# Down projections of three FFNs in seven products instead of eight, with a new memory layout

### Which function is being tuned?

```python
def swiglu(x, w_gate, w_up, w_down):
    return (jax.nn.silu(x @ w_gate) * (x @ w_up)) @ w_down

h = layer_norm(ALPHA * h + 0.5 * swiglu(h, ffa_gate, ffa_up, ffa_down), ln_a_g, ln_a_b)
z = h @ w_in + b_in
z_a = jax.nn.gelu(z[..., :2 * D_A])
y_a = chunked_sgu(z_a, w_s, b_s, ln_v_g, ln_v_b)          # u * (W_s LN(v) + b) within 128-token chunks
y_b = gated_short_conv(gate_b, gate_c, xt, conv_w)        # B * causal_conv3(C * x~)
h = layer_norm(ALPHA * h + concatenate([y_a, y_b]) @ w_out + b_out, ln_m_g, ln_m_b)
h = layer_norm(ALPHA * h + 0.5 * swiglu(h, ffc_gate, ffc_up, ffc_down), ln_c_g, ln_c_b)
```

### What was edited?

Three of the four FFNs (all but FFN a of pass 0) now have groups of 5, 4, 4, 4 and 5 pairs. The down projections of the first four groups, 17 pairs, are done as 2x2 block products in seven multiplications; the last group of 5 stays plain. One down panel is now 256 output columns wide; each of its seven products is only as many matmuls long as the group has pairs (5 or 4). It takes three copies by ScalarE from PSUM to PSUM, one from PSUM to SBUF, four sums of weight blocks and six additions into `res` by VectorE. Per pair VectorE also makes four sums of hidden tiles (`dve_h`). The memory is laid anew: the ring shrinks from 49,152 to 32,768 bytes per partition (four raw slots of 8,192), the weight sums have their own tensor `ext` with two halves, and a plain last group keeps its first down panel in `work`, two at the upper end of the ring and the fourth in `ext`. At the start of an FFN and of the mixer four tiles are begun together: the first eight of 16 steps of each of the four, then the last eight steps across all four; VectorE's order there changes too. The diff, cut to its core (the mixer's `pe_first_u` is built as `pe_first_four`):

```diff
--- before.py
+++ after.py
@@ -32,15 +32,14 @@
 
 
 NPR = F // 256
-GROUPS = {True: (6, 6, 5, 5), False: (6, 6, 5, 5)}
+GROUPS = {True: (6, 6, 5, 5), False: (5, 4, 4, 4, 5)}
 FIRST = {k: tuple(sum(v[:i]) for i in range(len(v))) for k, v in GROUPS.items()}
 STD = 2
 RAW = KD * 256 * 2
-EXT = 3 * 8 * 128 * 2
-EXT3 = 4 * 8 * 128 * 2
-RING = 3 * (RAW + EXT3)
-SCRATCH = 8192
-NSEM = 8
+RING = 4 * RAW
+EXT = 12288
+SCRATCH = 4096
+NSEM = 12
...
+WORK = 78848
+NH_RAW, NTH = 10, 5
+HID0, TH0, SG0, T0, M0 = 0, 20480, 35840, 44032, 68608
...
+    def sums_at(self, key, e, half):
+
+        if three(*key[0:2]):
+            flat = self.ext[:, 0:4096] if e == 0 else self.work[:, RB0 // 2:RB0 // 2 + 4096]
+            return flat.rearrange("p (i k n) -> p i k n", i=4, k=half)
+        o = e * EXT // 4
+        return self.ext[:, o:o + 3 * half * 128].rearrange("p (i k n) -> p i k n", i=3, k=half)
+
+    def in_ext(self):
+
+        n = len(self.panels)
+        before = sorted({i for i in self.ext_user if i is not None})
+        self.ext_user = [n, n]
+        return self.ext, before
+
+    def in_work(self, off, after):
+
+        return self.work[:, off // 2:off // 2 + 5120], [self.panel_no[after]]
...
+    def lay_ffn(self, P, w):
+        wg, wu, wd = self.wg[w].ap(), self.wu[w].ap(), self.wd[w].ap()
+        gs = groups(P, w)
+        for g, (first, npair) in enumerate(gs):
+            end = g == len(gs) - 1
+            src = lambda c, n: wd[first * 256:(first + npair) * 256, c:c + n]
+            if g == 0:
+                self.keep_together(RAW)
+            for q in range(first, first + npair):
+                if end and q == first + 2 and not three(P, w):
+                    self.add_panel((P, w, "d", g, 0), src(0, 512), 2 * npair, 512, 0,
+                                   self.in_work(TH0, (P, w, "d", g - 1, 7)))
+                half = 0 if q < STD else 8
+                self.add_panel((P, w, "g", q), wg[:, q * 256:(q + 1) * 256], KD, 256, half)
+                self.add_panel((P, w, "u", q), wu[:, q * 256:(q + 1) * 256], KD, 256, half)
+            if not end and not three(P, w):
+                for j in range(8):
+                    self.add_panel((P, w, "d", g, j), src(256 * j, 256), 2 * npair, 256, npair)
+            elif not end:
+                for cg in range(4):
+                    self.add_panel((P, w, "d", g, cg), src(cg * 512, 512), 2 * npair, 512)
+            else:
+                if three(P, w):
+                    self.keep_together(2 * npair * 1024, 3)
+                else:
+                    self.ring_at = RING - 2 * 2 * npair * 1024
+                for cg in range(0 if three(P, w) else 1, 4):
+                    self.add_panel((P, w, "d", g, cg), src(cg * 512, 512), 2 * npair, 512, 0, self.in_ext() if cg == 3 else None)
 
...
+    def pe_first_four(self, P, w, si):
+
+        pe = self.nc.tensor
+        c, n = subs(P, w)[si]
+        late = (P, "m", si) if w == "c" else None
+        tiles = []
+        if w == "a":
+            pe.wait_ge(self.s_x[P, si], 16)
+        for kind in ("g", "u"):
+            pn, view = self.pe_panel((P, w, kind, 0), si == 0)
+            for mm in range(2):
+                name = ("gate" if kind == "g" else "up", P, w, 0, si, mm)
+                freed_by = (self.s_act, "silu") if kind == "g" else (self.s_dve, "hid")
+                ps, before = self.take_bank(name, *freed_by, P, w, 0, si, mm)
+                tiles.append((name, ps, pn, view, mm))
+                if before:
+                    pe.wait_ge(before[0], self.at(*before[1:]))
+                for k in range(8):
+                    if late and len(tiles) == 1:
+                        pe.wait_ge(self.s_act, self.at("ln_out", *late, k))
+                    pe.matmul(ps[:, 0:n], view[:, k, mm * 128:(mm + 1) * 128], self.act[:, k, c:c + n],
+                              start=(k == 0), stop=False)
+                if mm:
+                    self.pe_stat(1)
+        for k in range(8, KD):
+            if late:
+                pe.wait_ge(self.s_act, self.at("ln_out", *late, k))
+            for name, ps, pn, view, mm in tiles:
+                i = pe.matmul(ps[:, 0:n], view[:, k, mm * 128:(mm + 1) * 128], self.act[:, k, c:c + n],
+                              start=False, stop=(k == KD - 1))
+                if k == KD - 1:
+                    i.then_inc(self.s_acc, self.mark("acc", name, ("panel_used", pn)))
+        for _ in range(2):
+            self.pe_stat(1)
+
...
+    def pe_down_seven(self, P, w, g, j):
+
+        pe = self.nc.tensor
+        first, npair = groups(P, w)[g]
+        ql = first + npair - 1
+        key = (P, w, g, j)
+        pn = self.panel_no[P, w, "d", g, j]
+        raw, sums = self.panels[pn]["view"], self.panels[pn]["sums"]
+        (c0, n), (c1, _) = TWO
+        hid = lambda k, c: self.hid(P, w, k, c, n)
+        a_free = self.take_wide(("A",) + key, self.s_dve, "down", P, w, g, 0, 2 * j)
+        e_free = self.take_wide(("E",) + key, self.s_act, "e5", *key)
+        self.seeded[("B",) + key] = self.take_wide(("B",) + key, self.s_dve, "D22", *key)
+        self.seeded[("C",) + key] = self.take_wide(("C",) + key, self.s_dve, "D12", *key)
+        self.seeded[("D",) + key] = self.take_wide(("D",) + key, self.s_dve, "down", P, w, g, 0, 2 * j + 1)
+        A, B, C, D, E = (self.ps[self.bank_of[(m,) + key]] for m in "ABCDE")
+
+        pe.wait_ge(self.s_pan[pn % NSEM], 16 * (pn // NSEM + 1))
+        if a_free:
+            pe.wait_ge(a_free[0], self.at(*a_free[1:]))
+        if j == 0:
+            pe.wait_ge(self.s_dve, self.at("hid", P, w, ql, 0, 0))
+        i = self.pe_eight(A, n, True, lambda k: raw[:, 2 * k, 0:128], lambda k: hid(2 * k, c0), npair)
+        i.then_inc(self.s_acc, self.mark("acc", ("P1",) + key))
+
+        if e_free:
+            pe.wait_ge(e_free[0], self.at(*e_free[1:]))
+        pe.wait_ge(self.s_dve, self.at("S1", *key))
+        if j == 0:
+            pe.wait_ge(self.s_dve, self.at("H1", P, w, ql))
+        i = self.pe_eight(E, n, True, lambda k: sums[:, 0, k, :], lambda k: self.th(0, k), npair)
+        i.then_inc(self.s_acc, self.mark("acc", ("P5",) + key))
+
+        pe.wait_ge(self.s_act, self.at("cAB", *key))
+        pe.wait_ge(self.s_dve, self.at("S2", *key))
+        if j == 0:
+            pe.wait_ge(self.s_dve, self.at("H2", P, w, ql))
+        i = self.pe_eight(B, n, False, lambda k: sums[:, 1, k, :], lambda k: self.th(1, k), npair)
+        i.then_inc(self.s_acc, self.mark("acc", ("P6",) + key))
+
+        if j == 0:
+            pe.wait_ge(self.s_dve, self.at("hid", P, w, ql, 0, 1))
+        i = self.pe_eight(A, n, False, lambda k: raw[:, 2 * k + 1, 0:128], lambda k: hid(2 * k + 1, c0), npair)
+        i.then_inc(self.s_acc, self.mark("acc", ("P2",) + key))
+
+        pe.wait_ge(self.s_act, self.at("cBC", *key))
+        pe.wait_ge(self.s_dve, self.at("S3", *key))
+        if j == 0:
+            pe.wait_ge(self.s_dve, self.at("H3", P, w, ql))
+        i = self.pe_eight(B, n, False, lambda k: raw[:, 2 * k, 128:256], lambda k: hid(2 * k, c1), npair)
+        i.then_inc(self.s_acc, self.mark("acc", ("P7",) + key))
+
+        pe.wait_ge(self.s_dve, self.at("S4", *key))
+        i = self.pe_eight(C, n, False, lambda k: sums[:, 2, k, :], lambda k: hid(2 * k + 1, c1), npair)
+        i.then_inc(self.s_acc, self.mark("acc", ("P3",) + key))
+
+        pe.wait_ge(self.s_act, self.at("cBD", *key))
+        if j == 0:
+            pe.wait_ge(self.s_dve, self.at("H4", P, w, ql))
+        i = self.pe_eight(D, n, False, lambda k: raw[:, 2 * k + 1, 128:256], lambda k: self.th(2, k), npair)
+        i.then_inc(self.s_acc, self.mark("acc", ("P4",) + key, ("panel_used", pn)))
 
...
+    def act_down_seven(self, P, w, g, j):
+
+        act = self.nc.scalar
+        key = (P, w, g, j)
+        self.act_seed("A", "B", "cAB", key, "P1")
+        act.wait_ge(self.s_acc, self.at("P5", *key))
+        if j >= 2:
+            act.wait_ge(self.s_dve, self.at("down", P, w, g, 1, 2 * (j - 2)))
+        else:
+            first, npair = groups(P, w)[g]
+            act.wait_ge(self.s_dve, self.at("hid", P, w, first + npair - 1, 0, 1))
+        act.activation(out=self.mt(3 + j % 2), in_=self.ps[self.bank_of[("E",) + key]][:, 0:512], func=AF.Copy).then_inc(
+            self.s_act, self.amark("e5", *key))
+        self.act_seed("B", "C", "cBC", key, "P6")
+        self.act_seed("B", "D", "cBD", key, "P7")
+
...
+    def mixed(self, P, w, q):
+
+        return not three(P, w) and group_of(P, w, q) < len(groups(P, w)) - 1
+
+    def dve_h(self, P, w, q, *names):
+
+        dve = self.nc.vector
+        g = group_of(P, w, q)
+        first, npair = groups(P, w)[g]
+        ql = q - first
+        (c0, n), (c1, _) = TWO
+        hid = lambda mm, c: self.hid(P, w, 2 * ql + mm, c, n)
+        if g and names[0] == "H1":
+            dve.wait_ge(self.s_acc, self.at("P4", P, w, g - 1, 7))
+        for name in names:
+            if name == "H1":
```

(189 more changed lines are left out.)

60 lines of the change are left out of this document (37 added, 23 removed).

### Where does the old version spend its time?

The page is one execution under the profiler, slowest core; times in us unless marked ns, Lnnn a source line. Parts: engine busy times, 40 slices in busy tenths (PEclk is TensorE's granted clock), DMA queues, the critical chain, the costliest instruction groups (busy, mean ns, idle before and its releaser), DMA issues.

```text
span 4479.0 us, 60341 instructions; the slowest of 8 cores (4439.3 to 4479.0 us)
## 1 busy us (share of the span) xinstructions
PE 4284.6 (96%) x21942; PEld 2142.1 (48%) x21942; DVE 1870.7 (42%) x3114; ACT 1082.9 (24%) x1828; POOL 535.4 (12%) x417
## 2 busy tenths in 40 slices
PE   6999999999998999999989999999999999999996
PEld 3666666654553444444434444444444444444442
DVE  2333233374436334333363333344653453434346
ACT  0102020262024212121441121124300530212125
POOL 1000000120012000000310000003010300100012
PEclk9999999999999999999999999999999999999998
DMA  9857575646634747475978585666465355866582
GB/s 157 131 62 85 65 92 69 98 54 85 80 48 57 103 66 98 66 102 66 123 191 110 66 104 64 88 76 99 62 84 74 50 66 76 91 88 77 73 112 78
DMA packets 575567, 384.63 MB, mean 86 GB/s; under 512 B 5297, under 2 KB 562481, under 8 KB 575026
## 3 DMA queue, kind: packets, MB, share of 16 engines
q0 software_dynamic: 555728, 343.96, 59.7%
q1 hardware_dynamic: 19554, 36.82, 2.6%
HBM read 706.87 MB, written 17.83 MB: 162 GB/s over the span
## 4 chain that ended last, share of the span: by engine, by line
PE 84%; DMA 5%; DVE 5%; issue 4%; ACT 2%; POOL 0%; DVEq 0%; ACTq 0%; POOLq 0%
PE ps L492 37%; PE ps L596 25%; PE ps L718 5%; PE ps L763 4%; PE ps L573 4%; DMA ring<-wg_a 2%; PE ps L733 2%; PE ps L484 2%; PE ps L699 2%; PE ps L673 2%; DVE res L1055 1%; DMA ring<-wu_a 1%; DVE ps L1042 1%; DMA ring<-wu_c 1%; DVE res L1052 1%
## 5 line engine op out<-in xcount | busy, mean ns | idle before, releaser
L596 PE MATMUL ps<-work,ring 128*128 128x512 bf16 (+1 forms) x6336 | 1230.9, 355 | 6.2 <-DVE res L1163 6.1
L492 PE MATMUL ps<-act,ring 128*128 128x512 bf16 (+1 forms) x5120 | 1073.0, 362 | 17.5 <-DMA ring<-wg_a 12.6
L596 PEld LDWEIGHTS ps<-work,ring 128*128 128x128 bf16 x6336 | 616.8, 97 | 609.1 <-issue 10.0
L492 PE MATMUL ps<-work,ring 128*128 128x512 bf16 (+1 forms) x3840 | 819.8, 363 | 14.8 <-ACT ps L859 12.7
L492 PEld LDWEIGHTS ps<-act,ring 128*128 128x128 bf16 x5120 | 500.3, 98 | 539.5 <-issue 25.6
L859 ACT ACTIVATE ps<-ps 128x512 f32<-128x512 f32 (+1 forms) x480 | 262.4, 547 | 2019.3 <-PE ps L492 1918.3
L492 PEld LDWEIGHTS ps<-work,ring 128*128 128x128 bf16 x3840 | 375.6, 98 | 406.9 <-issue 23.0
L1163 DVE TENSOR_TENSOR res<-ps,res 128x512 f32<-128x512 f32 (+1 forms) x432 | 272.0, 631 | 522.9 <-PE ps L596 510.5
L484 PE MATMUL ps<-act,ring 128*128 128x512 bf16 (+1 forms) x1152 | 241.2, 371 | 83.6 <-DMA ring<-wg_a 33.6
L1139 DVE TENSOR_TENSOR work<-ps,work 128x512 f32<-128x512 f32 (+1 forms) x160 | 103.4, 646 | 463.2 <-ACT ps L859 463.2
L1116 DVE TENSOR_TENSOR ring<-ring 128x1024 bf16<-128x1024 bf16 x160 | 109.9, 687 | 355.8 <-DMA ring<-wg_a 187.4
(11 more groups left out here) (102 smaller groups left out, 2933.8 us busy)
## 6 DMA issues: line engine op xcount, KB each, us to landing
ring<-wg_a POOLq DMA_DIRECT2D x44, 1024.0 KB, 12.5
ring<-wu_a POOLq DMA_DIRECT2D x44, 1024.0 KB, 10.8
ring<-wg_c POOLq DMA_DIRECT2D x44, 1024.0 KB, 10.8
ring<-wu_c POOLq DMA_DIRECT2D x44, 1024.0 KB, 9.9
ring<-w_in POOLq DMA_DIRECT2D x40, 1024.0 KB, 11.0
ring<-wd_a POOLq DMA_DIRECT2D x16, 1536.0 KB, 13.8
ring<-wd_c POOLq DMA_DIRECT2D x16, 1536.0 KB, 12.2
ring<-wd_a POOLq DMA_DIRECT2D x16, 1280.0 KB, 13.2
```

The source lines that it names most:

```text
L492: i = self.nc.tensor.matmul(ps[:, 0:n], lhs(k), rhs(k), start=(fresh and k == 0), stop=(k == 7), skip_group_check=True)
L596: i = pe.matmul(ps[:, 0:n], view[:, k, c4 * 128:(c4 + 1) * 128], self.hid(P, w, k, c, n), start=(k == 0), stop=(k == kk - 1))
```

### What were the times without the change?

| | |
|---|---|
| median of three runs | 4478.08 us (4474.64 to 4755.49) |
| the profiled execution's own time | 4480.12 us |
| its span on the slowest core (core 1) | 4479.0 us |
| granted TensorE clock, all cores | 0.983 to 0.986 |
| TensorE matmul busy | 4284.6 us, 96%, 21942 matmuls |
| VectorE busy | 1870.7 us, 42% |
| ScalarE busy | 1082.9 us, 24% |
| GpSimd busy | 535.4 us, 12% |
| chain of waits | PE 84%, DMA 5%, DVE 5%, issue 4%, ACT 2% |
| weights' queue (software) | 343.96 MB, 59.7% of 16 DMA engines |

### What happened to the run time?

New time over old: 1.0159, so slower.

The changed kernel is slower: the ratio to the kernel before is 1.0159, with a 95% interval of 1.0099 to 1.0219. The times compared in this document are of executions in which neither die ran at a markedly lower granted clock; slower ones, up to 16% longer, occur with every kernel here. The profiled execution took 4547.78 us with a span of 4546.7 us, against 4479.0 before; one more took 4570.75 us.

The account below looks back on a forecast made before the run. TensorE was taken to bound the kernel, busy for 96% of the span. Sum: 4478 - 89 (matmuls saved) + 48 (handoffs) - 30 (first tiles) + 12 (last group's ring) + 5 (group starts) = 4424 us, between 4370 and 4472.

Parts of the forecast that it names:

- Removed work: Seven-product down projections, 17 pairs in three FFNs: 8 of 64 matmuls saved a pair, 408 in all, 89 us won.
- Handoffs: ScalarE's three copies a panel in groups of four pairs: each stalls 0.22 us, 48 us lost over 72 panels.
- Group starts: Start of each group, where the last hidden tile and its sums come late: 5 us lost.
- First tiles in fours: First tiles begun four together, VectorE's hidden tiles ahead of the next norm: most of 33.0, part of 10.9 us waits removed, 30 won.
- The last group's tighter ring: Plain last group: second down panel lands 13.2 us after the last up panel, first covers 8.7; 12 us lost in three FFNs.
- The worst case: Hidden waits, VectorE's serial additions and last group's panels stall about a microsecond more per panel: 96 panels lose 100 us, 4525 us.

### Why the prediction of 4424 us was wrong

The prediction had the changed kernel at 4424 us, between 4370 and 4472; it took 4548.

**The step that failed: the main cause stood in the diff and was not in the sum.** The change halves the scratch for the descriptors of GpSimd's transfers (`SCRATCH`), from 8192 to 4096 bytes per partition, to make room in SBUF. GpSimd then has one large transfer in flight at a time instead of three. It waits inside the issue of the next one, with everything behind it in its queue. With this constant put back to 8192 in the changed kernel, and the bytes for it taken from idle space in its working tensor, the span fell by 98 us (4546.7 to 4448.5). With it halved in the kernel before, the span rose by 72 us (4479.0 to 4550.7). The prediction spoke of the ring and its panels, and never of this constant: it put its price at nothing without a reason.

**Where the 98 us were lost.** 37 were lost at the start, where the second weight panel was issued at 34.7 us instead of 4.0. 49 were lost in the last down projection of FFN c in pass 0. There the pair additions of the layer norm, work of GpSimd itself, stood behind blocked transfers, three the first time and two the second, and TensorE waited 39.6 and 18.7 us for them. 17 were lost in the first tiles of the three other FFNs; the remaining stages give back some 5. Part of it is TensorE's clock. That last down projection took 146 us at a granted clock of 0.78 of full speed on average, a mix of the 1.2 and the 2.4 GHz level; in the kernel before it took 77 us at 1.00. Right after the idle 39.6 us the next 20 matmuls took 6.84 us, later groups of 20 took 4.48.

**Removed work: right.** The change was to save 408 matmuls, 89 us. The counts are 21942 and 21534.

**Handoffs: right in mechanism and nearly in size.** The prediction said that a product of four matmuls, 0.87 us, can't cover a copy of partial sums by ScalarE with its two handovers, 1.09 us from one product's start to the dependent one, and so put 48 us in all. The dependent products came 1.04 to 1.14 us after the start. A panel of four pairs lost 0.73 us in three stalls, 53 us in 72 panels. A panel of five pairs took 7.69 us (1580.92 to 1588.61) against 35 x 0.216 = 7.56, about 3 us in 24 panels. With the full scratch and the copies cut to 64 of 512 columns, the stretches that hold these products, each FFN between its first two pairs and its last down projection, took 53 us less, and the kernel 62 us less. In the changed kernel these three stretches took 45 us less than before, where the matmul count alone says 89. The copies cost more than half of that; on the other side the TensorE waits that the profile lists in these stretches fell from 20.7 to 11.1 us.

**Group starts: 5 us expected.** TensorE's waits for the sums of hidden tiles and of weight blocks were 4.0 us in all.

**First tiles in fours: nearly right in size, where GpSimd lets them, with one effect missed.** The prediction expected to win 30 us from waits for VectorE and ScalarE. With the full scratch the first tiles of the three FFNs gain 18 us, and the two mixers, which start in the same way and were not counted, gain 17. TensorE's waits for VectorE in those first tiles fell from 30.7 to 3.0 us, but those for ScalarE rose from 10.9 to 21.2, where the prediction had them fall. With the halved scratch the gain in the FFNs is 1 us. The new order was not undone in a run of its own, so its share is read from the traces.

**The last group's tighter ring: right in mechanism, three times too small.** The prediction said that the second down panel waits for the last up panel and lands 13.2 us later, while the first covers 8.7. That is 4.5 us, or 13.5 in three FFNs; it put 12. With the full scratch the three last down projections are 20, 12 and 7 us longer than before, 39 in all. The wait for the panel itself is 5.8 us in the first; then GpSimd's additions come 6.1 us late behind the transfers, and the granted clock of the stage is 0.90 instead of 1.00. The rest of the first FFN, with two down panels in the ring instead of four, loses 7 us. A layout in which the last panels don't wait for the last up panel was not tried, so these 39 us are read from the traces, not isolated.

With the full scratch the changed kernel took 4449 us, 0.6% less than before and inside the predicted range, 25 us above the sum. That the rest of the sum comes so near is in part luck. The tighter ring cost some 34 us more than its 12, counting the first FFN, and the start 4; larger gains elsewhere, in the mixers and in the waits of the stretches named above, made up for about 15. The worst case that the prediction named, 4525 us from about a microsecond more in each of 96 panels, is near the measured time but by another path: it did not come, and the loss lay in GpSimd's queue.

### What carries over to other kernels?

Read every constant in a diff, those of the descriptor scratch and other buffers no less than the algorithm, and ask which queue runs in order behind it: a DMA issue that blocks holds the engine's own arithmetic too (here TensorE waited 96.9 us for GpSimd's additions instead of 13.1). Before shortening the pieces between two dependent handoffs, compare the shortest piece with the copy and its two handovers. Gaps of 0.2 to 0.3 us hardly appear among the waits, so take the pitch of a repeated unit from the timeline. A change that saves matmuls but needs memory takes that memory from somewhere. Here the price, 98 us, was larger than the 89 us of matmuls saved.

### What did the runs show of the hardware?

- With transfers of 2048 rows at the start of the kernel, GpSimd had three in flight at a scratch of 8192 bytes per partition, two at 4608 and one at 4096. With each of the three sizes the next one went out 0.3 to 0.4 us after the oldest had landed. At 4096 a transfer behind it waited 13 to 20 us at the start and at the last down projection of FFN c in pass 0, in time that the profile calls "issue".
- The gain is not in proportion to the bytes: 4096, 4608 and 8192 gave spans of 4546.7, 4470.5 and 4448.5 us, so the first 512 bytes won 76 us and the next 3584 won 22.
- After 39.6 us in which TensorE stood idle, the next 20 matmuls of the down projection, 512 columns each, took 6.84 us at a granted clock of 0.64, and the 20 after them 4.48 us at 1.00.
- A PSUM-to-PSUM copy by ScalarE of 64 instead of 512 columns takes 0.21 instead of 0.58 us (rows of the timeline with narrow and full copies), so most of it depends on the width.
